# Value projections in weight chunks of 512 columns by four k tiles

### What does this kernel compute?

```python
# layer 1: h = rms_norm(x, norm_mix)
q, k, v = ...split(h @ w_in)                    # v: 512 x 1024, 8 heads of 128
y_sb = stick_breaking_attention(qh, kh, vh)
# layer 2 (even): h = rmsnorm(x, even_norm1)
qa, ka, va, qd, kd, vd = split_cols(h @ even_w_in, (512,) * 6)   # va, vd: 512 x 512 each
o_a = moba_attention(...va...); o_b = diff_attention(...vd...)
# layer 3 (odd): h = rmsnorm(x, odd_norm1)
qc, kc, vc, cq, ckv, kr = split_cols(h @ odd_w_in, (512, 512, 512, 256, 128, 64))  # vc: 512 x 512
o_c = dilated_attention(...vc...)
```

### What was edited?

A chunk of a value projection now holds 512 columns by four k tiles. A pair of chunks covers the same 512 columns as before: the first chunk starts the sums of four token blocks in four banks, the second one ends them. Every matmul moves 512 columns, and there are 480 in place of 960. A bank holds one token block, so the factor of DVE's multiplication is one scalar for each partition (`tensor_scalar`) in place of a broadcast tensor of two. TensorE counts five events in a pair: the first chunk done, and the four banks. ScalarE refills the first slot ahead of the copies of a pair. The host lays the weights out to match.

```diff
--- before.py
+++ after.py
@@ -363,15 +363,16 @@
                 for i in repeat(pe, chunks // 2):
                     for c in range(2):
                         chunk(i * 2, n0 + c)
-                        w = [(wh[:, c, k * 2 * P:(k + 1) * 2 * P], wl[:, c, k * 2 * P:(k + 1) * 2 * P])
-                             for k in range(KT)]
-                        for j in range(2):
-                            pe.wait_ge(sem(read), i * 4 + (2 * c + j + 1))
-                            for b in range(2):
-                                tokens = slice((2 * j + b) * P, (2 * j + b + 1) * P)
-                                last = products(bank[2 * c + j][:, b * 2 * P:(b + 1) * 2 * P],
-                                                [(h[:, tokens], l[:, tokens]) for h, l in x], w)
-                            last.then_inc(sem(ready), 1)
+                        w = [(wh[:, c, k * S:(k + 1) * S], wl[:, c, k * S:(k + 1) * S]) for k in range(KT // 2)]
+                        for b in range(NB):
+                            if c == 0:
+                                pe.wait_ge(sem(read), i * 4 + (b + 1))
+                            tokens = slice(b * P, (b + 1) * P)
+                            last = products(bank[b][:, :],
+                                            [(h[:, tokens], l[:, tokens]) for h, l in x[4 * c:4 * c + 4]], w,
+                                            start=c == 0, stop=c == 1)
+                            if c == 1 or b == NB - 1:
+                                last.then_inc(sem(ready), 1)
 
             def paired(name, chunks, x0, x1, ready, read0, read1, free_after, x0_ready=None, x1_ready=None,
                        norm=None, at=0, free=None):
@@ -863,15 +864,15 @@
                         refill(c, n0 + c, i * 2)
 
             def value_copies(name, chunks, ready, read):
+
                 n0 = BASE[name] + 2
                 for i in repeat(act, chunks // 2):
-                    for c in range(2):
-                        for j in range(2):
-                            act.wait_ge(sem(ready), i * 4 + (2 * c + j + 1))
-                            act.activation(vt[:, 2 * j:2 * j + 2, cut(i * S + c * 2 * P, 2 * P)],
-                                           bank[2 * c + j][:, :].rearrange("p (b n) -> p b n", b=2),
-                                           ACT.Copy).then_inc(sem(read), 1)
-                        refill(c, n0 + c, i * 2)
+                    act.wait_ge(sem(ready), i * 5 + 1)
+                    refill(0, n0, i * 2)
+                    for b in range(NB):
+                        act.wait_ge(sem(ready), i * 5 + (b + 2))
+                        act.activation(vt[:, b, cut(i * S, S)], bank[b][:, :], ACT.Copy).then_inc(sem(read), 1)
+                    refill(1, n0 + 1, i * 2)
 
             def gates(b, name, ready, gate, prod, refilled=False):
 
@@ -901,6 +902,15 @@
                     for c in range(2):
                         act.wait_ge(sem(ready), i * (2 * per) + per * (c + 1))
                         refill(c, n0 + c, i * 2)
+
+            def value_refills(name, chunks, ready):
+
+                n0 = BASE[name] + 2
+                for i in repeat(act, chunks // 2):
+                    act.wait_ge(sem(ready), i * 5 + 1)
+                    refill(0, n0, i * 2)
+                    act.wait_ge(sem(ready), i * 5 + 5)
+                    refill(1, n0 + 1, i * 2)
 
             def projected_out(name, ready, read, v, gain, g0):
 
@@ -1135,7 +1145,7 @@
 
             deviation(2)
             refills("eqk", 8, "eqk_ready", 2)
-            refills("ev", 4, "ev_ready", 2)
+            value_refills("ev", 4, "ev_ready")
             attend(("diff", 4, 0), ("moba", 4, 8))
             act.wait_ge(sem("diff_var"), 1)
             act.activation(dss, dss, ACT.Sqrt).then_inc(sem("diff_std"), 1)
@@ -1153,7 +1163,7 @@
             for t in range(2):
                 act.wait_ge(sem("c_var"), t + 1)
                 act.activation(tmpa[:, t, :], tmpa[:, t, :], ACT.Sqrt).then_inc(sem("c_std"), 1)
-            refills("ov", 2, "ov_ready", 2)
+            value_refills("ov", 2, "ov_ready")
             for t in range(3):
                 act.wait_ge(sem("c_normed"), t + 1)
                 act.activation(ch[t], qk[:, 8 + t, :], ACT.Copy).then_inc(sem("ch_ready"), 1)
@@ -1226,13 +1236,10 @@
             def scaled_values(name, chunks, ready, read):
 
                 for i in repeat(dve, chunks // 2):
-                    for c in range(2):
-                        for j in range(2):
-                            dve.wait_ge(sem(ready), i * 4 + (2 * c + j + 1))
-                            dve.tensor_tensor(vt[:, 2 * j:2 * j + 2, cut(i * S + c * 2 * P, 2 * P)],
-                                              bank[2 * c + j][:, :].rearrange("p (b n) -> p b n", b=2),
-                                              token_rstd[:, 2 * j:2 * j + 2].unsqueeze(2).to_broadcast([P, 2, 2 * P]),
-                                              ALU.mult).then_inc(sem(read), 1)
+                    for b in range(NB):
+                        dve.wait_ge(sem(ready), i * 5 + (b + 2))
+                        dve.tensor_scalar(vt[:, b, cut(i * S, S)], bank[b][:, :], token_rstd[:, b:b + 1], None,
+                                          ALU.mult).then_inc(sem(read), 1)
 
             def products(name, first, ready, gate, prod):
 
@@ -1620,6 +1627,11 @@
     return [_chunk(w[:, c:c + 2 * P]) for c in range(0, w.shape[1], 2 * P)]
 
 
+def _halves(w):
+
+    return [_chunk(w[k * S:(k + 1) * S, c:c + S]) for c in range(0, w.shape[1], S) for k in range(2)]
+
+
 def _pairs(a, b):
     return [c for pair in zip(_chunks(a), _chunks(b)) for c in pair]
 
@@ -1685,12 +1697,12 @@
     wpool = [np.concatenate([wp[:, c], np.zeros_like(wp[:, c])], axis=1) for c in range(2)]
 
     ckv = np.concatenate([od[:, 1792:1920], od[:, 1920:1984], od[:, 1920:1984]], axis=1)
-    main = (_chunks(wi[:, 2 * D:4 * D]) + _chunks(wi[:, 4 * D:5 * D]) + _pairs(gate[2], wb[2])
+    main = (_chunks(wi[:, 2 * D:4 * D]) + _halves(wi[:, 4 * D:5 * D]) + _pairs(gate[2], wb[2])
             + _chunks(wi[:, 0:D]) + wpool + _pairs(gate[0], wb[0]) + _chunks(wi[:, D:2 * D]) + _pairs(gate[1], wb[1])
             + _chunks(w_out[0]) + _pairs(w_ffn_gate[0], w_ffn_up[0])
             + _chunks(ev[:, 0:1024]) + _chunks(ev[:, 1536:2560])
-            + _chunks(ev[:, 1024:1536]) + _chunks(ev[:, 2560:3072]) + _chunks(even_w_out_2[0]) + ffn(0)
-            + _chunks(od[:, 0:1024]) + _chunks(od[:, 1536:1792]) + _chunks(ckv) + _chunks(od[:, 1024:1536])
+            + _halves(ev[:, 1024:1536]) + _halves(ev[:, 2560:3072]) + _chunks(even_w_out_2[0]) + ffn(0)
+            + _chunks(od[:, 0:1024]) + _chunks(od[:, 1536:1792]) + _chunks(ckv) + _halves(od[:, 1024:1536])
             + [_chunk(uq), _chunk(ukv)] + _chunks(odd_w_out_2[0]) + ffn(1))
     assert len(main) == MAIN, (len(main), MAIN)
     downs = _downs(w_ffn_down[0]) + _downs(ffn_w_out_2[0]) + _downs(ffn_w_out_2[1])
```

### Where does the old version spend its time?

The page is one execution under the profiler, slowest core; times in us unless marked ns, Lnnn a source line. Parts: engine busy times, 40 slices in busy tenths (PEclk is TensorE's granted clock), DMA queues, the critical chain, the costliest instruction groups (busy, mean ns, idle before and its releaser), DMA issues.

```text
span 2422.1 us, 28760 instructions
## 1 busy us (share of the span) xinstructions
PE 2293.8 (95%) x10610; PEld 1855.4 (77%) x10610; DVE 890.1 (37%) x1221; ACT 836.2 (35%) x1097; POOL 943.1 (39%) x279
## 2 busy tenths in 40 slices
PE   6998998998889999999998999999999899999997
PEld 4786776776677888888887778888888767788885
DVE  3025307127335111243126562333432646333234
ACT  4325423226323222332124443333322444333321
POOL 3431243432333434554441134445644123444453
PEclk9997999999899999999999999999999999999998
DMA  4210122221222222223231022222232111222221
GB/s 154 88 71 18 50 89 87 87 104 53 70 87 87 87 104 87 84 95 116 87 105 44 27 87 95 95 98 77 91 124 96 44 53 70 100 91 104 77 94 71
DMA packets 32551, 202.71 MB, mean 84 GB/s; under 512 B 3884, under 2 KB 4140, under 8 KB 13420
## 3 DMA queue, kind: packets, MB, share of 16 engines
q1 hardware_dynamic: 29932, 192.94, 22.5%
q0 software_dynamic: 2560, 8.97, 1.3%
HBM read 199.74 MB, written 2.15 MB: 83 GB/s over the span
## 4 chain that ended last, share of the span: by engine, by line
PE 43%; issue 41%; POOL 10%; DVE 3%; ACT 1%; DMA 0%; POOLq 0%; DVEq 0%; SPq 0%; ACTq 0%; PEldq 0%
PE bank L284 11%; PE bank L285 11%; PE bank L286 11%; POOL w_low L703 10%; PE bank L480 2%; PE bank L457 2%; PE bank L553 1%; PE bank L467 1%; DVE pool_a L1479 1%; PE bank L540 1%; PE bank L567 1%; PE bank L510 1%; PE bank L521 0%; DMA columns<-cols 0%; DVE rstd L1186 0%
## 5 line engine op out<-in xcount | busy, mean ns | idle before, releaser
L703 POOL TENSOR_TENSOR w_low<-raw,w_high 128x2048 fp32r<-128x2048 f32 x194 | 896.1, 4619 | 1243.4 <-ACT w_high L835 1230.7
L284 PE MATMUL bank<-x_low,w_high 128*128 128x512 f32 x1728 | 683.2, 395 | 27.4 <-POOL w_low L703 10.8
L285 PE MATMUL bank<-x_high,w_high 128*128 128x512 f32 x1728 | 676.9, 392 | 0.0
L286 PE MATMUL bank<-x_high,w_low 128*128 128x512 f32 x1728 | 676.4, 391 | 0.0
L835 ACT ACTIVATE w_high<-raw 128x2048 fp32r<-128x2048 f32 x192 | 366.6, 1909 | 553.4 <-PE bank L286 553.4
L284 PEld LDWEIGHTS bank<-x_low,w_high 128*128 128x128 f32 x1728 | 327.1, 189 | 104.6 <-issue 33.8
L285 PEld LDWEIGHTS bank<-x_high,w_high 128*128 128x128 f32 x1728 | 327.1, 189 | 70.9 <-issue 3.1
L286 PEld LDWEIGHTS bank<-x_high,w_low 128*128 128x128 f32 x1728 | 327.0, 189 | 68.3
L284 PE MATMUL bank<-act_low,w_high 128*128 128x512 f32 x528 | 208.7, 395 | 1.3 <-POOL w_low L703 1.3
L286 PE MATMUL bank<-act_high,w_low 128*128 128x512 f32 x528 | 208.4, 395 | 0.0
L285 PE MATMUL bank<-act_high,w_high 128*128 128x512 f32 x528 | 208.4, 395 | 0.0
(11 more groups left out here) (224 smaller groups left out, 2469.5 us busy)
## 6 DMA issues: line engine op xcount, KB each, us to landing
raw<-wmain SPq DMA_DIRECT2D x146, 1024.0 KB, 4.8
raw<-wdown SPq DMA_DIRECT2D x48, 704.0 KB, 4.0
bias<-distance_table POOLq DMA_DIRECT2D x28, 256.0 KB, 3.4
x_residual<-x SPq DMA_DIRECT2D x2, 1024.0 KB, 6.1
out<-qk SPq DMA_DIRECT2D x8, 256.0 KB, 2.0
rg_blocks<-rg POOLq DMA_DIRECT2D x1, 1024.0 KB, 4.9
matrices<-mats SPq DMA_DIRECT2D x1, 512.0 KB, 9.9
rope<-rope POOLq DMA_DIRECT2D x1, 512.0 KB, 6.8
```

Of the source, the lines that this page charges most:

```text
L284: pe.matmul(target, sh, ml, start=start and k == 0, stop=False)
L285: pe.matmul(target, sh, mh, start=False, stop=False)
L286: last = pe.matmul(target, sl, mh, start=False, stop=stop and k == n - 1)
L703: pool.tensor_tensor(wl[:, c, :], raw[:, c, :], wh[:, c, :].bitcast(F32), ALU.subtract).then_inc(low_ready, 1)
```

### How fast was the old version?

| | us |
|---|---|
| median of 3 runs | 2422.78 |
| lowest and highest | 2412.05, 2425.14 |
| the profiled execution, its time | 2423.84 |
| its span in the trace | 2422.1 |
| PE (TensorE matmul) busy | 2293.8 (95%) |
| PEld (its weight loads) busy | 1855.4 (77%) |
| DVE, ACT, POOL busy | 890.1 (37%), 836.2 (35%), 943.1 (39%) |

### What was expected?

The prediction took TensorE to set the pace in the value stages. 480 savings of 0.0131 us gave 6.3 us, with nothing counted for other effects, so 2416.5 us, range 2407 to 2425.

### Did it help?

The kernel needs nearly the same time, 0.4% less.

| | before | after |
|---|---|---|
| median of 20 runs each, us | 2420.61 | 2407.80 |
| lowest and highest, us | 2411.89, 2425.14 | 2402.93, 2416.09 |
| ratio to before, 95% interval | | 0.996 (0.9948 to 0.9972) |
| the profiled execution, us | 2423.84 | 2415.09 |
| its span and mean granted clock of TensorE | 2422.1, 0.977 | 2413.4, 0.979 |

The kernel became 0.4% faster: 9.7 us by the ratio, 6.8 to 12.6 us by its interval, which is 0.28 to 0.52 per cent. The ratio is that of the means, 2419.3 and 2409.6 us. The medians lie further apart, 12.8 us, because the runs fall into groups, as the last part of the experiments shows.

A forecast was written before the change was run, and what follows sets the result against it.

The forecast's parts named there:

- the term: Value-projection matmuls on TensorE: two narrow cost 0.2398 us, one wide 0.2267 us; 0.0131 us saved 480 times is 6.3 us.
- the spread of 13 us: Times of the kernel before spread by 13 us; that alone may carry the verdict over the bound.
- strongest way to a slower kernel: Each of 20 bank waits in five pairs opens a 0.65 us gap, adding 13 us, ending at 2429.5 us; held unlikely.
- first slot's earlier refill: Layer 1: first slot refilled ahead of the copies, not after two; TensorE isn't waiting for weights there, so worth nothing.
- The DVE form: Last eviction before the attention scores: one scalar per partition may shorten the 0.78 us wait by under 0.1 us; counted nothing.
- fixed cost: Value-projection matmuls on TensorE: the saving looks like a fixed cost of some 13 ns to each matmul.

### Why was the prediction right, and where its terms were off?

**The main cause.** What made the kernel faster is the number of matmuls. Value projections move the same columns in 480 matmuls of 512 columns where there were 960 of 256. At the full granted clock a matmul of 512 columns follows the last one after 0.2267 us, and one of 256 columns after 0.1199 us. The difference, 0.1068 us, is 256 columns at 2.4 GHz (0.1067 us); so each matmul costs its columns and 13 ns. 480 matmuls less are 6.3 us. Each matmul comes with a load of weights, so whether the 13 ns belong to the matmul or to its load no run separates. With the changed kernel's matmuls cut in two halves of 256 columns, and all else of the change kept, the time was back at that of before: ratio 0.9995 (0.9978 to 1.0012), and within 0.1 us of it (standard error 0.5 us) at a like granted clock.

**The sum.** The prediction took 6.3 us from that pace, and forecast 2416.5 us for the median with a range from 2407 to 2425. The measured median is 2407.8 us, the ratio 0.996 (0.9948 to 0.9972). In the traces the three value stages became 2.5, 2.4 and 1.5 us shorter, 6.5 us in all, of which some 0.2 us are a slower clock at the start of the odd stage in the kernel before. So in the stages the term was right in kind and in size. At a like granted clock the whole kernel became 7.6 us faster (standard error 0.4 us). It gained nothing with the matmuls halved, so the 1.3 us beyond the term seem to hang on the width as well, but where in the kernel they arise no run shows.

**What the sum left out.** 2407.8 us stands 8.7 us below the forecast and 0.8 us inside its range, so that the range held it is in part luck. The old median of three runs was 2422.78 us, and 20 runs gave 2420.61 us, which is 2.2 us of it. The 1.3 us beyond the term are a second part. What is left, 5.2 us, goes with the clock: the kernel before takes some 2421 us at a mean granted clock near 0.978 and 2411 us at 0.983, and its median falls among its runs at 0.977 to 0.979, while that of the changed kernel falls among its runs at 0.980 to 0.982. Of the runs with 512-column value matmuls 15 of 32 had that middle clock, of those with 256 columns 2 of 35. The prediction warned that the spread of 13 us could carry the verdict, but it put no term for it into the sum. The spread is not even noise around a middle; it is made of levels that go with the clock.

**No gaps at the banks.** The prediction's strongest way to a slower kernel was that each of the twenty waits for a bank opens a gap of 0.65 us. None did: in the changed kernel PE is busy in all 42.00 us of the even stage's stretch, and 60 groups of three matmuls follow at 0.680 us each. In all three value stages only the first matmul is followed after more than 0.25 us (0.33, 0.33 and 0.64 us). The waits come a block of twelve matmuls apart, and the copies were done long before: in the even stage the first pair's copies start at 1217.10, 1219.81, 1222.53 and 1225.25 us and take 0.75 us each, and a bank is written again three blocks, 8.2 us, after its sums end.

**The refill and the order.** The prediction counted nothing for the first slot's earlier refill in layer 1. The kernel with halved matmuls keeps the earlier refill, the bank for each token block and the new events, and it gained nothing over before (ratio 0.9995). So that step held.

**The DVE form: this step missed.** One factor for each partition was to shorten, by under 0.1 us, TensorE's wait for the last eviction (the copy of a bank to `v_tokens` by VectorE, DVE). The eviction became longer: 0.751 us for the multiplication by a scalar of each partition against 0.692 us for the broadcast tensor. TensorE's wait behind the odd value stage grew from 0.78 to 0.84 us with it. It was not counted in the sum, and 0.06 us in two stages is too little to be seen: with the old form put back alone the kernel took 2409.5 us, ratio 0.9963 (0.9947 to 0.9979).

**The fixed cost has a floor under it.** The prediction called the 13 ns a fixed cost to each matmul. From 512 to 256 columns that holds. With matmuls of 128 columns the pace was 0.111 us at the full clock, not the 0.067 us that columns and 13 ns would give, with the weight loads busy throughout; the kernel took 2596.7 us, of which some 76 us are a stage at half the granted clock. The step from 256 to 512 columns stands above that floor, so the forecast was not hurt.

### What carries over to other kernels?

Take the pace of matmuls from the distance of their starts at two widths before a change of width: the part that is the same at both is what each matmul costs, and times the number saved it is the gain, here 13 ns and 6.3 us of 2420. Where runs list their granted clock, compare runs of a like clock first: between the lowest and the highest level of the clock lay 10 us here, more than the change was worth.

### What was unexpected of the hardware?

- A matmul of 128 columns saves next to nothing against one of 256: 0.111 us against 0.120 us at the full clock, with a load of 128 x 128 weights for each. The Trainium skill, "TensorE: Matmul & The Clock Gate", section "LDWEIGHTS (loading the stationary operand)", gives a load the time of its columns over 1.2, from which 107 ns is an estimate for 128 columns; the measured floor of 111 ns is near it, but no run here separates the load from the matmul.
- The pace lies 13 ns above the columns at 256 and at 512 alike. The Trainium skill, the same page, section "Back-to-back issue gap", states N / 2.4 + 2.5 ns for an isolated matmul at the full clock, from which 215.8 ns is an estimate for 512 columns. The trace of the kernel before, a stream in which each matmul has a weight load, has 226.7 ns, and 106.8 ns between 256 and 512 columns: the slope agrees, the constant doesn't, and the measurement decides.
- The three value stages of the run with 128-column matmuls kept TensorE and its weight loads equally busy, and the granted clock was 1.00, 0.50 and 1.00 in them. In the even stage the pace fell to half 1.3 us after the first matmul, which had followed a gap of 0.65 us, and the granted clock stayed at 0.50 for the whole stretch of 161 us. What told that stage from the others no run shows.
- DVE took 0.751 us to multiply 128 x 512 floats of PSUM by a scalar of each partition, and 0.692 us to multiply them by a broadcast tensor. The Trainium skill, "VectorE: DVE Perf Modes", section "The TRN2 errata — SBUF-src ops pay a fixed extra latency per instruction", has (N + 151) / 0.96 ns for a float32 `tensor_tensor` add, 691 ns at 512; the 692 ns of this multiplication by a broadcast tensor agree with it.
